# Parameters from ScalarE's queue, tokens by halves of grid columns, and two projections woven into the token transposes

## The chip, the cores and the metric

One core of one Trainium2 chip runs the whole layer. The metric is the device time of one execution in microseconds; three runs of the kernel before gave 2355.53, 2355.92 and 2364.61 us (median 2355.92).

## The reference

One layer of a diffusion backbone over 1024 latent tokens (a grid of 16 rows by 64 columns) and 256 context tokens, width 1024, all in float32:

```
m = silu(c) @ w_ada + b_ada                       # six vectors; the first two are shift1 and scale1
u = x * (1 + scale1) + shift1                     # the same for the context with c_ctx
proj = u @ w_in                                   # 3088 columns: LRU x, LRU gate, q, k, v, g, decay rank 16
x_lru = centred_dwconv(x_lru)                     # 4 taps within a grid row
h = rglru_scan(x_lru), both directions            # in token order
o = gla_chunked(q, k, v), both directions         # tokens in column-major order of the grid
y = concat(h * gelu(gate), rmsnorm(o) * silu(g)) @ w_out
x = LN(alpha * x + gate1 * y)
h = modulate(x, shift2, scale2); top-4-of-32 clamped SwiGLU experts; x = LN(alpha * x + gate2 * moe(h))
```

## The kernel before

Each engine runs its own program and waits on semaphores. The work around the change is the first stage, some 75 us of 2352.

**Loads.** SyncE (SP) issues every load of this stage from one queue, in program order: ten small parameter rows into `prow` (helper `param`, L432), four pieces of 2 MB of `w_ada` (L446), the tokens `x` in two transfers of 2 MB, four tiles of 128 tokens each (L448 and L449), the context of 1 MB (L450), then three tiles of `w_in` of 512 KB (`proj_tile`, L457, into the ring `wring`), the LRU gate weights (L472), the first 1 MB piece of the second part of `w_ada` (L463), a broadcast of `b_ada`, and the v columns of `w_in` (L480).

**Modulation.** TensorE turns the parameter rows (L682), and VectorE copies them to `par`. ScalarE makes silu of both conditioning vectors (L1026). TensorE multiplies them with the four pieces of `w_ada` as each lands (L689, 16 matmul instructions each). ScalarE and VectorE copy the result to `arow1` (L1031, L1286), TensorE turns it (`turn_ada`, L698), and VectorE adds the bias and makes `ada1`, ready at L1292.

**Tokens.** TensorE transposes the tokens in 24 steps n (L710): 8 blocks of 128 channels for each of three groups of tokens (grid rows 0 to 7, grid rows 8 to 15, context). A step is four transposes (two for the context) into one of four PSUM banks; ScalarE takes the even steps (L1037) and VectorE the odd ones (L1298), which apply scale and shift and write `uT` in column-major order of the grid. `turn_ada` stands after the first four steps, since no bank is left by then.

**Projections.** `jobs` lists the projections; jobs 0, 1 and 2 are the first 128 LRU channels for columns 0 to 511 of `uT`, 512 to 1023, and the context. A job contracts 8 blocks of `uT` with a tile of `w_in` (L776); each of its 8 matmuls shows as two instructions in the trace. Job 0 needs all of `uT[:, :, 0:512]`, that is, the grid columns 0 to 31 of all 16 grid rows; with whole grid rows in each transfer, that needs both. TensorE waits for all 24 steps ahead of job 0.

**What follows.** ScalarE starts the convolution of each of the three jobs (L1109). VectorE adds the taps (L1423) for jobs 0 and 1 once job 1 has been started by ScalarE, then those of job 2. The first LRU gate matmul (L743) waits for them. From there a list `plan`, written out in program order for every engine, weaves gates, jobs and pieces of the second modulation together; nothing in it is tied to a time.

Of the kernel before, what the change touches and what calls it, by code (L numbers as in the profile page):

```python
# [20 lines left out]
P = 128  # L21
BANK = 512
# [15 lines left out]
def layer(nc, x, c, ctx, c_ctx, w_ada, b_ada, w_in, conv_w, conv_b, lru_wa, lru_ba, lru_wx, lru_bx,  # L38
          lru_lam, gla_wa, gla_ba, gla_norm_g, w_out, ln1_g, ln1_b, w_router, b_router, w_gate,
          b_gate, w_up, b_up, w_down, b_down, ln2_g, ln2_b, out):  # L40
    SEQ, D = x.shape[1], x.shape[2]
    CTX = ctx.shape[1]
    L = SEQ + CTX
    GRID_W = 64
    ROWS = SEQ // GRID_W
    KD = D // P
# [33 lines left out]
    with ctxs:  # L80
# [54 lines left out]
        prow = reg(O_L, P)  # L135
        xin = reg(O_QT, NT + NTC, D)
        uT = reg(O_U, KD, L)
        wv = reg(4096, KD, BANK)
        WRING = 3
        wring = [reg(O_W + 1024 * s, KD, P) for s in range(WRING)]  # L140
# [116 lines left out]
        ps = [psall[:, i * BANK:(i + 1) * BANK] for i in range(8)]  # L257
# [14 lines left out]
        d_par, d_lruw, d_bada, d_wv = sem("d_par"), sem("d_lruw"), sem("d_bada"), sem("d_wv")  # L272
# [3 lines left out]
        d_x = [sem(f"d_x{i}") for i in range(3)]  # L276
        d_win = [sem(f"d_win{i}") for i in range(WRING)]
        par_turned, par_ready, cs_ready = sem("par_turned"), sem("par_ready"), sem("cs_ready")
        ada_used, ada1_ready, adarow_done = sem("ada_used"), sem("ada1_ready"), sem("adarow_done")
        x_turned, uT_act, uT_dve = sem("x_turned"), sem("uT_act"), sem("uT_dve")  # L280
        proj_done, proj_act, proj_dve, conv_started = sem("proj_done"), sem("proj_act"), sem("proj_dve"), sem("conv_started")
# [44 lines left out]
        jobs = []  # L326
# [38 lines left out]

        def uT_in(n):
            v = ps[4 + n % 4]
            return v[:, :].rearrange("p (r w) -> p r w", w=GRID_W) if n < 16 else v[:, 0:CTX]

        def uT_out(n):  # L370
            return colmajor(uT[:, n % 8, 0:SEQ], 8 * (n // 8), 8) if n < 16 else uT[:, n % 8, SEQ:L]

        def grid_half(ap, seg):
            w0, w1 = seg[0] // ROWS, seg[1] // ROWS
# [4 lines left out]

        def half(ap):  # L380
            return ap[:, :].rearrange("p (w r) -> p w r", r=ROWS)

        def colmajor(ap, r0, nr):
            return ap.rearrange("p (w r) -> p r w", r=ROWS)[:, r0:r0 + nr, :]


        order = [[NCH + i for i in range(NCHC)] + list(range(NCH)),
                 [NCH + NCHC - 1 - i for i in range(NCHC)] + list(range(NCH))[::-1]]
# [34 lines left out]

        @block.sync
        def _(sp):
            def rows(src, n):
                return src.rearrange("(a b) -> a b", b=P) if n else src

            at = [0]

            def param(ap, n):
                sp.dma_start(prow[at[0]:at[0] + n, :], ap).then_inc(d_par, 16)  # L432
                at[0] += n

            param(c[0].rearrange("(a b) -> a b", b=P), 8)
            param(c_ctx.rearrange("(a b) -> a b", b=P), 8)
            param(b_ada[0, 0:2 * D].rearrange("(a b) -> a b", b=P), 16)
            param(conv_w[0].rearrange("t (a b) -> (t a) b", b=P), 16)
            param(conv_b[0].rearrange("(a b) -> a b", b=P), 4)
            for v in (lru_ba, lru_bx, lru_lam):  # L440
                param(v[0].rearrange("d (a b) -> (d a) b", b=P), 8)
            param(gla_ba[0].rearrange("d (a b) -> (d a) b", b=P), 4)
            param(gla_norm_g[0].rearrange("(a b) -> a b", b=P), 4)
            wada_v = w_ada[0].rearrange("(k p) n -> p k n", p=P)
            for j in range(4):
                sp.dma_start(wada1[j], wada_v[:, 2 * j:2 * j + 2, 0:4 * BANK]).then_inc(d_wada[j], 16)  # L446
            x_v = x[0].rearrange("(t p) d -> p t d", p=P)
            sp.dma_start(xin[:, 0:4], x_v[:, 0:4]).then_inc(d_x[0], 16)  # L448
            sp.dma_start(xin[:, 4:8], x_v[:, 4:8]).then_inc(d_x[1], 16)  # L449
            sp.dma_start(xin[:, 8:10], ctx[0].rearrange("(t p) d -> p t d", p=P)).then_inc(d_x[2], 16)  # L450
            win_v = w_in[0].rearrange("(k p) n -> p k n", p=P)

            def proj_tile(n):
# [8 lines left out]
                c0 = 2 * D + i * AS  # L462
                sp.dma_start(wada2, wada_v[:, :, c0:c0 + AS]).then_inc(d_adaw, 16)  # L463

            for n in range(WRING):
                proj_tile(n)
            sp.wait_ge(const_ready, 2)
            for d in range(2):
# [209 lines left out]
        def _(pe):  # L678
# [6 lines left out]
            for k in range(KD):  # L685
                if k % 2 == 0:
                    pe.wait_ge(d_wada[k // 2], 16)
                for j in range(4):
                    mm = pe.matmul(ps[1][32 * j:32 * j + 2, :], csil[:, k, :], wada1[k // 2][:, k % 2, j * BANK:(j + 1) * BANK],  # L689
                                   start=(k == 0), stop=(k == KD - 1), skip_group_check=True)  # L690
            mm.then_inc(ada_used, 1)

            def turn_ada():
                pe.wait_ge(arow1_ready, 4)
                for q in range(2 * KD):
                    j, m = q // 4, q % 4
                    r = slice(32 * j, 32 * j + 2)
                    mm = pe.transpose(ps[j][:, 2 * m:2 * m + 2], arow1[r, m * P:(m + 1) * P], ident[r, r])  # L698
                mm.then_inc(arow1_out, 1)

            n = 0
            for grp, (t0, t1) in enumerate(((0, 4), (4, 8), (8, 10))):
                pe.wait_ge(d_x[grp], 16)
                for k in range(KD):
                    if n == 4:
                        turn_ada()
                    if n >= 4:
                        pe.wait_ge((uT_act, uT_dve)[n % 2], (n - 4) // 2 + 1)
                    for i, t in enumerate(range(t0, t1)):
                        mm = pe.transpose(ps[4 + n % 4][:, i * P:(i + 1) * P], xin[:, t, k * P:(k + 1) * P], ident[:, :])  # L710
                    mm.then_inc(x_turned, 1)
                    n += 1

            pe.wait_ge(uT_act, 12)
            pe.wait_ge(uT_dve, 12)

            def decay_logits(pr, d):
                n = 3 * (2 * pr + d)
# [12 lines left out]
            for what, i in plan:  # L731
                if what in ("gate_r", "gate_i"):
                    g, (j, d) = what == "gate_i", (i // 2, i % 2)
                    e, cnt = freed[job_of["conv", j, segs_all[2]]]
                    pe.wait_ge((proj_act, proj_dve)[e], cnt)
                    if i == 0 and not g:
                        pe.wait_ge(d_lruw, 16 * 12)
                    for b, (s0, s1) in enumerate(segs_all):
                        if 2 * i + g:
                            pe.wait_ge(lru_sig, 3 * (2 * i + g - 1) + b + 1)  # L740
                            if b == 2 and 2 * i + g > 1:
                                pe.wait_ge(adarow_done, 2 * i + g - 1)
                        pe.matmul(ps[JB + b][:, 0:s1 - s0], lruw[:, (d * 2 + g) * JL + j, :], XL[:, j, s0:s1],  # L743
                                  start=True, stop=True).then_inc(lru_mm, 1)
                if what == "ada":
                    if i == 0:
                        continue
                    if i == 1:
                        pe.wait_ge(const_ready, 3)
                    pe.wait_ge(ada_summed, i)  # L750
                    pe.wait_ge(lru_sig, min(3 * i + 3, 12 * JL))
                    pe.matmul(ps[7][:, CTX:CTX + AS], ones[:, :], ada_sum, start=True, stop=True).then_inc(ada2_mm, 1)
                if what == "z":
                    decay_logits(0, i)
                if what != "job":
                    continue
                kind, j, seg, n = jobs[i]
                if i >= JB:
                    e, cnt = freed[i - JB]
                    pe.wait_ge((proj_act, proj_dve)[e], cnt)  # L760
                if kind == "v":
                    pe.wait_ge(d_wv, 16)
                    for k in range(KD):
                        mm = pe.matmul(ps[i % JB][:, :], uT[:, k, j * P:(j + 1) * P], wv[:, k, :], start=(k == 0), stop=(k == KD - 1))  # L764
                else:
                    w = tiles[n][3]
                    if i == 0 or jobs[i - 1][3] != n:
                        pe.wait_ge(d_win[n % WRING], 16 * (n // WRING + 1))
                    if kind == "alow":
                        for kk in range(2):  # L770
                            for q in range(4):
                                k = 2 * q + kk
                                mm = pe.matmul(ps[i % JB][32 * q:32 * q + w, 0:seg[1] - seg[0]], wring[n % WRING][:, k, 0:w],
                                               uT[:, k, seg[0]:seg[1]], start=(kk == 0), stop=(kk == 1), skip_group_check=True)
                    for k in range(KD if kind != "alow" else 0):
                        mm = pe.matmul(ps[i % JB][0:w, 0:seg[1] - seg[0]], wring[n % WRING][:, k, 0:w],  # L776
                                       uT[:, k, seg[0]:seg[1]], start=(k == 0), stop=(k == KD - 1))
                mm.then_inc(proj_done, 1)
# [243 lines left out]
        @block.scalar  # L1022
        def _(act):
            ch = Chain(act, ach)
            act.wait_ge(par_ready, 1)
            act.activation(csil[:, :, :], par[:, 0:2 * KD].rearrange("p (a k) -> p k a", a=2), ACT.Silu).then_inc(cs_ready, 1)  # L1026
            act.wait_ge(par_ready, 2)
# [5 lines left out]
            for n in range(0, 24, 2):  # L1033
                grp, k = n // 8, n % 8
# [979 lines left out]
```

## Time and profile before

| what | value |
|---|---|
| median of the three runs | 2355.92 us |
| span of the profiled execution | 2352.5 us |
| TensorE busy | 2191.9 us, 93% |
| VectorE, ScalarE, GpSimd busy | 43%, 20%, 19% |
| HBM traffic of the whole span | 218 GB/s |
| first projection matmul starts | 48.86 us |
| first LRU gate matmul starts | 72.95 us |

The page gives the profiled execution's span, from its first to its last instruction; that execution has no device time of its own beside it, and the median of the runs is 3.4 us above the span. In timelines the first number is the start in microseconds from the span's start, the second the duration of the group; in brackets stands the idle time ahead of it and what ended it.

### The profile page before, as it was taken

What the parts mean: (1) busy time and instruction counts of PE and PEld (TensorE: products, weight loads), DVE (VectorE), ACT (ScalarE), POOL (GpSimd) and SP (SyncE); (2) the same over time, 40 slices, a digit from 0 to 9 for tenths busy, and PEclk for the clock granted to TensorE, in tenths of its full rate; (3) what the DMA queues carried; (4) which work ended last, traced back from release to release, by engine and by line L of the source; (5) the groups of instructions that cost most, each with busy time, mean ns of one, the idle gap of its engine ahead of it and who ended that gap; (6) DMA issues with size and microseconds to landing.
All of it is one profiled execution on the core that took longest, in us unless ns stands there. A gap on an engine that the chain in (4) does not pass through costs nothing.

```text
span 2352.5 us, 33568 instructions
## 1 busy us (share of the span) xinstructions
PE 2191.9 (93%) x9959; PEld 1018.7 (43%) x9960; DVE 1021.4 (43%) x1587; ACT 466.7 (20%) x624; POOL 444.8 (19%) x417
## 2 busy tenths in 40 slices
PE   5889999879968999999999899999999999999995
PEld 3444444464544444443443344444443444444442
DVE  3575754465775243444334243423253333222235
ACT  2334434331220111111111111111111111111113
POOL 0010100001231122222222132312213222122110
PEclk9989999889968999999999999999999999999997
DMA  8222221012252776889489999747899558897644
GB/s 330 84 67 69 89 72 36 1 73 84 89 214 91 240 296 213 298 291 400 135 284 399 355 354 407 256 158 246 297 376 349 204 174 297 291 324 240 214 128 154
DMA packets 168969, 510.55 MB, mean 217 GB/s; under 512 B 16434, under 2 KB 51002, under 8 KB 167770
## 3 DMA queue, kind: packets, MB, share of 16 engines
q1 hardware_dynamic: 153802, 474.25, 53.9%
q0 software_dynamic: 15120, 35.67, 6.9%
q8 instruction: 30, 0.49, 0.1%
q14 instruction: 17, 0.14, 0.0%
HBM read 480.51 MB, written 31.46 MB: 218 GB/s over the span
## 4 chain that ended last, share of the span: by engine, by line
PE 85%; DVE 7%; DMA 3%; issue 2%; ACT 1%; SPq 1%; DVEq 0%; POOL 0%; POOLq 0%
PE psall L605 27%; PE psall L633 14%; PE psall L609 10%; PE psall L776 10%; PE psall L637 5%; PE psall L614 4%; PE psall L764 3%; PE psall L887 2%; PE psall L881 2%; DMA arena<-in_w_down_dram 2%; PE psall L674 1%; PE psall L743 1%; DMA arena<-in_x_dram 1%; PE psall L642 1%; DVE arena L1423 1%
## 5 line engine op out<-in xcount | busy, mean ns | idle before, releaser
L605 PE MATMUL psall<-arena 128*128 128x512 f32 x1472 | 645.7, 597 | 27.5 <-issue 22.3
L605 PEld LDWEIGHTS psall<-arena 128*128 128x128 f32 x1472 | 278.6, 191 | 373.0 <-issue 373.0
L633 PE MATMUL psall<-arena 128*128 128x512 f32 x736 | 323.5, 598 | 4.8 <-DVE arena L1792 3.2
L609 PE MATMUL psall<-arena 128*64 128x512 f32 x1152 | 258.5, 600 | 8.9 <-DVE arena L1629 3.7
L1618 DVE STREAM_TRANSPOSE arena<-arena 128x1024 f32<-128x1024 f32 x49 | 61.0, 1246 | 453.6 <-PE psall L605 276.5
L776 PE MATMUL psall<-arena 128*128 128x512 f32 (+1 forms) x608 | 246.5, 563 | 0.7 <-ACT arena L1037 0.7
L633 PEld LDWEIGHTS psall<-arena 128*128 128x128 f32 x736 | 139.5, 191 | 183.3 <-issue 183.3
L1217 ACT COPY arena<-psall 128x512 f32<-128x512 f32 x49 | 28.7, 586 | 792.1 <-PE psall L674 792.1
L1792 DVE COPY arena<-psall 128x512 f32<-128x512 f32 x49 | 33.9, 692 | 323.3 <-PE psall L674 323.1
L776 PEld LDWEIGHTS psall<-arena 128*128 128x128 f32 x608 | 116.5, 192 | 120.6 <-issue 116.3
L1220 ACT ACTIVATE arena<-arena 128x1024 f32<-128x1024 f32 x49 | 51.8, 1057 | 582.5 <-DVE arena L1626 582.5
L1607 DVE TENSOR_TENSOR arena<-psall,arena 32x256 f32<-32x256 f32 (+2 forms) x123 | 79.8, 649 | 191.8 <-PE psall L633 147.7
L1893 POOL DMA_INDIRECT arena<-h_rows,lruw x144 | 147.0, 1021 | 83.0 <-POOL lruw L1886 39.4
L609 PEld LDWEIGHTS psall<-arena 128*64 128x64 f32 x1152 | 83.7, 138 | 167.4 <-issue 167.4
L637 PE MATMUL psall<-arena 128*64 128x512 f32 x576 | 128.6, 595 | 8.0 <-DMA arena<-in_w_down_dram 7.4
L1886 POOL COPY lruw<-arena 128x4 int32 (+1 forms) x48 | 9.2, 191 | 631.0 <-DVE arena L1618 602.5
L614 PE MATMUL psall<-arena 128*32 128x256 f32 x2048 | 117.3, 381 | 2.5 <-issue 1.4
L1907 POOL DMA_INDIRECT stream_rows<-arena,lruw x57 | 92.9, 1630 | 93.9 <-DMA stream_rows<-arena,lruw 42.2
L1612 DVE SCALAR_TENSOR_TENSOR arena<-arena,lruw,adarow 32x256 f32<-32x256 f32 (+2 forms) x123 | 90.9, 739 | 6.7
L614 PEld LDWEIGHTS psall<-arena 128*32 128x32 f32 x2048 | 64.1, 110 | 60.3 <-issue 22.9
L1626 DVE TENSOR_TENSOR arena<-psall,arena 32x256 f32<-32x256 f32 (+2 forms) x123 | 78.0, 634 | 14.0 <-PE psall L605 13.0
L637 PEld LDWEIGHTS psall<-arena 128*64 128x64 f32 x576 | 41.6, 137 | 91.6 <-issue 91.6
(319 smaller groups left out, 2098.6 us busy)
## 6 DMA issues: line engine op xcount, KB each, us to landing
arena<-in_w_gate_dram SPq DMA_DIRECT2D x128, 1024.0 KB, 6.5
arena<-in_w_up_dram SPq DMA_DIRECT2D x128, 1024.0 KB, 8.6
arena<-in_w_down_dram SPq DMA_DIRECT2D x128, 1024.0 KB, 8.9
arena<-in_w_ada_dram SPq DMA_DIRECT2D x16, 1024.0 KB, 5.3
arena<-in_w_ada_dram SPq DMA_DIRECT2D x4, 2048.0 KB, 14.2
arena<-in_w_in_dram SPq DMA_DIRECT2D x16, 512.0 KB, 4.0
arena<-in_x_dram SPq DMA_DIRECT2D x2, 2048.0 KB, 28.4
arena<-in_w_out_dram SPq DMA_DIRECT2D x1, 4096.0 KB, 14.1
```

The lines of the kernel that those rows point to most:

```text
L605: mm = pe.matmul(ps[2 * g + s], xT[:, k, :], w[:, s * BANK:(s + 1) * BANK], start=(k == 0), stop=(k == KD - 1))
L609: mm = pe.matmul(ps[2 * g][HT * j:HT * j + HT, :], xT[:, k, 0:HT], w[:, j * BANK:(j + 1) * BANK], start=(k == 0), stop=(k == KD - 1), skip ...
L614: mm = pe.matmul(ps[2 * g + 1][QR * j:QR * j + QR, 0:QW], xT[:, k, r], w[:, j * QW:(j + 1) * QW], start=(k == 0), stop=(k == KD - 1), skip ...
L633: mm = pe.matmul(ps[6 + s], aT[:, k, :], w[:, s * BANK:(s + 1) * BANK], start=(k == 0), stop=(k == KD - 1))
L637: mm = pe.matmul(ps[6][HT * j:HT * j + HT, :], aT[:, k % 4, HT * (k // 4):HT * (k // 4) + HT], w[:, j * BANK:(j + 1) * BANK], start=(k == ...
L764: mm = pe.matmul(ps[i % JB][:, :], uT[:, k, j * P:(j + 1) * P], wv[:, k, :], start=(k == 0), stop=(k == KD - 1))
L776: mm = pe.matmul(ps[i % JB][0:w, 0:seg[1] - seg[0]], wring[n % WRING][:, k, 0:w], uT[:, k, seg[0]:seg[1]], start=(k == 0), stop=(k == KD - 1))
L1607: mm = dve.tensor_tensor(yb[p0:p1, c:c + n], psY[p0:p1, c:c + n], ebias[p0:p1, 2, b:b + n], ALU.add)
L1612: mm = dve.scalar_tensor_tensor(out=yb[p0:p1, c:c + n], in0=yb[p0:p1, c:c + n], scalar=(wcolq if c else wcol)[p0:p1], in1=adarow[p0:p1, 3, ...
L1626: mm = dve.tensor_tensor(gb[p0:p1, c:c + n], psG[p0:p1, c:c + n], ebias[p0:p1, 0, b:b + n], ALU.add)
L1893: pool.indirect_dma_start(out=xg[:, CW * t:CW * (t + 1)], out_offset=None, in_=h2_dram.rearrange("a (j n) -> (a j) n", n=CW), in_offset=ba ...
L1907: return pool.indirect_dma_start(out=to, out_offset=bass.IndirectOffsetOnAxis(ap=index, axis=0), in_=yb[:, cols], in_offset=None, bounds_c ...
```

## The change

Five things change, all ahead of the first LRU gate.

- The ten parameter rows are loaded from ScalarE's queue, not SP's. SP's first transfer is the first piece of `w_ada`.
- `x` is loaded in eight transfers of 512 KB, four for each half s. A transfer holds the grid rows 4i to 4i+3 and the grid columns 32s to 32s+31. Its source pattern has the counts 4 (rows), 32 (columns), 1024; its destination is 128 partitions by 1024.
- SP's order becomes: `w_ada`, `x` half 0, tile 0 of `w_in`, `x` half 1, context, tiles 1 and 2.
- `turn_ada` moves ahead of all token transposes.
- Steps 8 to 15 of the transposes alternate with the matmuls of job 0, two blocks behind, and steps 16 to 23 with those of job 1; job 2 follows. The main loop skips jobs 0 to 2.

```diff
         def uT_in(n):
             v = ps[4 + n % 4]
-            return v[:, :].rearrange("p (r w) -> p r w", w=GRID_W) if n < 16 else v[:, 0:CTX]
+            return v[:, :].rearrange("p (r w) -> p r w", w=GRID_W // 2) if n < 16 else v[:, 0:CTX]
 
         def uT_out(n):
-            return colmajor(uT[:, n % 8, 0:SEQ], 8 * (n // 8), 8) if n < 16 else uT[:, n % 8, SEQ:L]
+            if n >= 16:
+                return uT[:, n % 8, SEQ:L]
+            return uT[:, n % 8, BANK * (n // 8):BANK * (n // 8 + 1)].rearrange("p (w r) -> p r w", r=ROWS)
...
         @block.sync
         def _(sp):
-            param(c[0].rearrange("(a b) -> a b", b=P), 8)
...
             wada_v = w_ada[0].rearrange("(k p) n -> p k n", p=P)
             for j in range(4):
                 sp.dma_start(wada1[j], wada_v[:, 2 * j:2 * j + 2, 0:4 * BANK]).then_inc(d_wada[j], 16)
-            x_v = x[0].rearrange("(t p) d -> p t d", p=P)
-            sp.dma_start(xin[:, 0:4], x_v[:, 0:4]).then_inc(d_x[0], 16)
-            sp.dma_start(xin[:, 4:8], x_v[:, 4:8]).then_inc(d_x[1], 16)
-            sp.dma_start(xin[:, 8:10], ctx[0].rearrange("(t p) d -> p t d", p=P)).then_inc(d_x[2], 16)
+            x_v = x[0].rearrange("(i r s w) d -> s i r w d", i=4, r=4, s=2)
+
+            def grid_columns(s):
+                for i in range(4):
+                    sp.dma_start(xin[:, 4 * s + i], x_v[s, i]).then_inc(d_x[s], 16)
+
...
-            for n in range(WRING):
+            grid_columns(0)
+            proj_tile(0)
+            grid_columns(1)
+            sp.dma_start(xin[:, 8:10], ctx[0].rearrange("(t p) d -> p t d", p=P)).then_inc(d_x[2], 16)
+            for n in range(1, WRING):
                 proj_tile(n)
...
-            n = 0
+            turn_ada()
+
+            def conv_k(i, k):
+                seg = jobs[i][2]
+                if k == 0:
+                    pe.wait_ge(uT_act, 4 * i + 4)
+                    pe.wait_ge(uT_dve, 4 * i + 4)
+                    if i == 0:
+                        pe.wait_ge(d_win[0], 16)
+                mm = pe.matmul(ps[i][:, 0:seg[1] - seg[0]], wring[0][:, k, :], uT[:, k, seg[0]:seg[1]],
+                               start=(k == 0), stop=(k == KD - 1))
+                if k == KD - 1:
+                    mm.then_inc(proj_done, 1)
+
             for grp, (t0, t1) in enumerate(((0, 4), (4, 8), (8, 10))):
-                pe.wait_ge(d_x[grp], 16)
+                pe.wait_ge(d_x[grp], 16 * (4 if grp < 2 else 1))
                 for k in range(KD):
-                    if n == 4:
-                        turn_ada()
+                    n = KD * grp + k
                     if n >= 4:
                         pe.wait_ge((uT_act, uT_dve)[n % 2], (n - 4) // 2 + 1)
                     for i, t in enumerate(range(t0, t1)):
                         mm = pe.transpose(ps[4 + n % 4][:, i * P:(i + 1) * P], xin[:, t, k * P:(k + 1) * P], ident[:, :])
                     mm.then_inc(x_turned, 1)
-                    n += 1
-
-            pe.wait_ge(uT_act, 12)
-            pe.wait_ge(uT_dve, 12)
+                    if grp and k >= 2:
+                        conv_k(grp - 1, k - 2)
+                for k in range(KD - 2 if grp else KD, KD):
+                    conv_k(grp - 1, k)
+            for k in range(KD):
+                conv_k(2, k)
...
-                if what != "job":
+                if what != "job" or i < 3:
                     continue
...
         @block.scalar
         def _(act):
             ch = Chain(act, ach)
+            at = [0]
+
+            def param(ap, n):
+                act.dma_start(prow[at[0]:at[0] + n, :], ap).then_inc(d_par, 16)
+                at[0] += n
+
+            param(c[0].rearrange("(a b) -> a b", b=P), 8)
...
             act.wait_ge(par_ready, 1)
```

## Rows read from the trace of the kernel before

**Rows 1.** The page: span, TensorE's busy time, granted clock in 40 slices

```profile
span 2352.5 us, 33568 instructions
PE 2191.9 (93%) x9959; PEld 1018.7 (43%) x9960; DVE 1021.4 (43%) x1587; ACT 466.7 (20%) x624; POOL 444.8 (19%) x417
...
PEclk9989999889968999999999999999999999999997
```

**Rows 2.** The chain that ended last, in order of time: start, us, what

```profile
6.59 25.40 DMA arena<-in_x_dram
48.86 13.99 PE psall L776 x32
```

**Rows 3.** Timeline of SP's queue: start, duration of issuing

```profile
0.83 0.39 SPq L432 DMA_DIRECT2D arena<-in_c_dram  x1
...
4.49 2.06 SPq L446 DMA_DIRECT2D arena<-in_w_ada_dram  x4
6.59 0.52 SPq L448 DMA_DIRECT2D arena<-in_x_dram  x1
7.15 6.92 SPq L449 DMA_DIRECT2D arena<-in_x_dram  x1
...
23.72 17.27 SPq L457 DMA_DIRECT2D arena<-in_w_in_dram  x3
```

**Rows 4.** Timeline, 8 to 49 us: modulation and token transposes

```profile
8.19 0.40 PE L682 MATMUL psall<-ident,arena 84*128 84x84 f32 x1 [8.19 <-POOL ident L1841]
...
21.93 3.45 PE L689 MATMUL psall<-arena,csil 128*2 128x512 f32 x16 [3.08 <-DMA arena<-in_w_ada_dram]
...
26.91 1.90 PE L689 MATMUL psall<-arena,csil 128*2 128x512 f32 x16 [1.54 <-DMA arena<-in_w_ada_dram]
...
32.04 3.56 PE L710 MATMUL psall<-ident,arena 128*128 128x128 f32 x16 [3.23 <-DMA arena<-in_x_dram]
...
35.53 0.45 PE L698 MATMUL psall<-ident,adarow 2*128 2x2 f32 x16
...
36.70 3.25 ACT L1037 ACTIVATE arena<-psall,ada 128x512 f32<-128x512 f32 x3 [6.64 <-DVE ada L1292]
...
37.96 10.22 PE L710 MATMUL psall<-ident,arena 128*128 128x128 f32 x64 [1.99 <-ACT arena L1037]
...
48.86 11.40 PE L776 MATMUL psall<-arena 128*128 128x512 f32 x26 [0.69 <-ACT arena L1037]
```

**Rows 5.** Timeline, 56 to 73 us: from job 0 to the first LRU gate

```profile
56.06 1.22 ACT L1109 ACTIVATE arena<-psall,par 128x512 f32<-128x512 f32 x1 [7.69 <-PE psall L776]
62.87 1.22 ACT L1109 ACTIVATE arena<-psall,par 128x512 f32<-128x512 f32 x1 [5.58 <-PE psall L776]
64.24 6.93 DVE L1423 SCALAR_TENSOR_TENSOR arena<-psall,par,arena 128x512 f32<-128x512 f32 x6 [15.48 <-ACT arena L1109]
...
66.33 0.56 ACT L1109 ACTIVATE arena<-psall,par 128x256 f32<-128x256 f32 x1 [2.23 <-PE psall L776]
71.32 1.52 DVE L1423 SCALAR_TENSOR_TENSOR arena<-psall,par,arena 128x254 f32<-128x254 f32 x3 [0.15 <-DVE arena L1423]
72.95 4.06 PE L743 MATMUL psall<-arena,lruw 128*128 128x512 f32 x6 [6.67 <-DVEq L1425]
```

**Rows 6.** Stretches of 2 us: busy and count by engine, clock, DMA share, GB/s

```profile
32.00:34.00 2.00, 1.96 (x9) 1.96 (x10) 0.00 (x0) 0.00 (x0) 0.00 (x0) 0.50 1.02 408
...
40.00:42.00 2.00, 2.00 (x11) 2.00 (x10) 1.40 (x2) 1.38 (x2) 0.00 (x0) 0.50 1.16 292
...
44.00:46.00 2.00, 2.00 (x16) 1.40 (x14) 2.00 (x3) 2.00 (x4) 0.00 (x0) 1.00 0.81 170
```

**Rows 7.** DMA packets of three stretches: 1.5 to 2.1, 2.54 to 3.0, 27 to 32 us

```profile
DMA packets 16, 0.00 MB, mean 7 GB/s; under 512 B 8, under 2 KB 16, under 8 KB 16
...
DMA packets 32, 0.01 MB, mean 18 GB/s; under 512 B 16, under 2 KB 32, under 8 KB 32
...
DMA packets 517, 2.05 MB, mean 410 GB/s; under 512 B 16, under 2 KB 16, under 8 KB 517
```

More of the change, by code:

```diff
@@ L381, in half @@
             return ap[:, :].rearrange("p (w r) -> p w r", r=ROWS)
-        def colmajor(ap, r0, nr):
-            return ap.rearrange("p (w r) -> p r w", r=ROWS)[:, r0:r0 + nr, :]
         order = [[NCH + i for i in range(NCHC)] + list(range(NCH)),
@@ L425, in _ @@
         def _(sp):
[L426 to L433, printed above, removed]
-            param(c[0].rearrange("(a b) -> a b", b=P), 8)
[L436 to L443, printed above, removed]
             wada_v = w_ada[0].rearrange("(k p) n -> p k n", p=P)
@@ L1024, in _ @@
             ch = Chain(act, ach)
+            at = [0]
[3 more added lines that the diff above has]
+            param(c[0].rearrange("(a b) -> a b", b=P), 8)
+            param(c_ctx.rearrange("(a b) -> a b", b=P), 8)
+            param(b_ada[0, 0:2 * D].rearrange("(a b) -> a b", b=P), 16)
+            param(conv_w[0].rearrange("t (a b) -> (t a) b", b=P), 16)
+            param(conv_b[0].rearrange("(a b) -> a b", b=P), 4)
+            for v in (lru_ba, lru_bx, lru_lam):
+                param(v[0].rearrange("d (a b) -> (d a) b", b=P), 8)
+            param(gla_ba[0].rearrange("d (a b) -> (d a) b", b=P), 4)
+            param(gla_norm_g[0].rearrange("(a b) -> a b", b=P), 4)
             act.wait_ge(par_ready, 1)
```

## The prediction

> **What bounds the kernel now.** I read the page first. TensorE is busy for 93% of the span and its clock is near full in all but a few slices [rows 1]. The change touches only the first 75 us, so the question is what sets the moment at which the first LRU gate starts, and whether what follows moves with it. The chain in order of time answers the first part: up to 32 us it is the transfer of `x`, from 48.86 us the matmuls of jobs 0 and 1 [rows 2]. The timeline fills in the middle. The four pieces of `w_ada` land one behind the other; TensorE starts on the third at 21.93 and the fourth at 26.91 us. The first half of `x` lands at 32.04, the bias and scale are ready at 36.70, and the transposes end near 48.2 [rows 4]. All 16 DMA engines are busy meanwhile: share 1.02 and 408 GB/s [rows 6]. Then come job 0, ready for ScalarE at 56.06, job 1 at 62.87 and job 2 at 66.33, the taps from 64.24 to 72.84, and the gate at 72.95 [rows 5]. VectorE has nothing to do before ScalarE has started job 1, so the end of job 1 sets the gate: 72.95 - 62.87 = 10.08 us, of which nothing changes in the diff. Behind the gate every engine follows one written list by semaphores; no timer or load from outside runs along with it. So I count a shift of job 1's end in full, as a shift of the whole kernel.
>
> **SP's queue without the parameters.** SP's first `w_ada` issue is at 4.49 us and its first of all at 0.83 [rows 3]. Ten issues leave, 3.66 us. The pieces land one after the other, so the last is there at 26.91 - 3.66 = 23.25 us. The ten now stand ahead of ScalarE's work, which at this time is only the silu of their own result; queued behind them are ScalarE's first two activations, and TensorE's `w_ada` matmuls wait for those. TensorE turned the parameters at 8.19 when GpSimd's identity was ready, not when they had landed [rows 4], so some of their landing is covered. If the queue of 8 MB of weights held them up wholly, to 23.25 us, four pieces at 1.9 to 3.45 us each [rows 4] would end at 31 to 37 us. That is free only if tokens come later still, which is the point below.
>
> **`turn_ada` ahead of the tokens.** The matmuls of the last piece take 1.9 us, the copies and the turn add what lay between them before: 28.8 to 30.3 for the copies, and 35.53 to 36.70 for turn and bias [rows 4]. Bias and scale are there at about 23.25 + 1.9 + 1.5 + 1.2 = 27.9 us, 8.8 us earlier than before. With tokens landing at 28.4 (32.04 - 3.66) this would pay at once.
>
> **The transfer of `x`.** This is the step that decides. Before, half of `x` was one transfer with 128 partitions outermost on both sides; it took 32.04 - 26.91 = 5.13 us on all 16 engines [rows 4, 6]. Now each piece has a source of 4 rows by 32 columns. No transfer of before has this shape, so I look at how transfers were shared out. Each ends with small packets under 512 B. The first parameter, 8 rows, has 8 packets of data and 8 small ones; the third, 16 rows, has 16 and 16; the half of `x`, 512 rows of 4 KB, has only 16 small ones to its 501 of data in the stretch [rows 7]. The small packets are as many as the outermost count where that is 8 or 16, and 16 where it is 128: I read them as one signature of each engine that took part. A transfer whose outermost count is 4 would then run on 4 engines, all of its 128 rows of 4 KB on them. The bounds are 5.13 us for a half if the pieces spread over all 16 engines, and 5.13 x 16/4 = 20.5 us if four engines carry them. I take 20.5: in the three transfers whose share can be read, the count follows the outermost dimension, and the source's is now 4.
>
> The Trainium skill says the same as a rule, in "DMA: Bandwidth & Descriptors", section "Why a DMA increments its semaphore by 16 and not by 1": the engine count is the largest number up to 16 that divides the outermost count of both patterns, and on the hardware queues it is always the lowest-numbered engines. By that rule it is 4 here, the same four for all eight pieces; the 8, 16 and 16 of the rows agree with it, and no row here has two sides that differ. By the sentence on the lowest-numbered engines the eight pieces do not run beside each other.
>
> So: half 0 from 23.25 to 43.8 us; tile 0 of `w_in`, 0.52 MB at the 292 GB/s of its kind [rows 6], 1.8 us, to 45.6; half 1 to 66.1 us. The context and the two tiles behind it come by about 72.5, the gate weights, the next 1 MB of `w_ada` and the v columns after that; SP took 17.27 us over three tiles because its queue was full [rows 3], and it will stand longer now, but the first of these is wanted only by the gate near 97 us.
>
> **Transposes and jobs 0 to 2.** Half 0's eight steps run from 43.8 to about 49 and are hidden under the wait for half 1. From 66.1: 32 transposes at 0.11 us at full clock (0.22 us is what 16 took in 3.56 us at clock 0.50 [rows 4, 6]; at clock 1.00, 16 in 2.00 us, with waits [rows 6]) are 3.5 us, and job 0 is 62.87 - 56.06 = 6.8 us [rows 5]: 10.3 us. TensorE comes from 17 us of idleness, as it came from idleness at 32.04 and at 37.96, and both times ran some 3.3 to 4 us at clock 0.50 [rows 6]; half of that is lost, 1.8 us. Job 0 ends at 78.2. Then 16 transposes and job 1: 1.8 + 6.8 = 8.6 us, to 86.8. ScalarE and VectorE need 1.2 us for a step each and take turns, so a pair of steps, 2.6 us on TensorE, covers them; if interleaving hindered the weight loads by 0.1 us at each of 32 changes it would add 3 us, and where transposes and turns met before there was no gap [rows 4]. I take nothing for it. Before, job 1 was ready for ScalarE at 62.87. **Sum: 86.8 - 62.9 = 23.9 us later.** The gate moves to 96.9. The profiled span becomes 2352.5 + 23.9 = 2376.4; the median of the runs was 3.4 us above its span, so I say 2355.9 + 23.9 = 2379.8, and 2379.5 as the number.
>
> **Rivals.** (a) *The pieces use all 16 engines,* because the 128 partitions of the other side are what is cut, or because each piece takes other engines than the last. Then half 0 is there at 28.4, its steps last until 34.9, tile 0 comes at 30.2 and half 1 at 35.3. From there 10.3 + 1.8 + 8.6 = 20.7 us give job 1's end at 56.0: 6.9 us earlier, 2349.0. The 128 rows outermost before speak for it; the counts of small packets against. This is the case on the other side. It decides as soon as a half takes less than about 8.6 us, where job 1 ends at 62.9 as before: 23.25 + 1.8 + 20.7 = 45.75, and two halves may use 17.1 us. It needs no other change. (b) *Four engines, but each of them faster alone,* since what they shared, the memory, is now free: at 10% more, 3.7 us less in two halves, 2376. Against it: at 408 GB/s the busy share was already 1.02, that is, each engine was busy all the time [rows 6]. (c) *Four engines, and the pieces don't follow each other without gaps:* one issue of `x` took 0.52 us [rows 3]; eight such gaps are 4.2 us, 2384. (d) *Parameters late from ScalarE's queue.* In the forecast this is hidden until 43.8 us. With (a) it would bring bias and scale at up to 40 rather than 27.9, push half 0's steps to 45 and job 1's end to about 64: 1 us slower than before, 2357. Both queues run on the same engines, and 84 rows of 512 B are little, so I give it next to nothing.
>
> The Trainium skill ("DMA: Bandwidth & Descriptors", "Issuing engines are not separate DMA queues") says that transfers from several engines interleave on the same 16 and that only issue time is saved; the 3.66 us above are that issue time, and no row here shows two hardware queues side by side.
>
> **How the numbers follow.** Four engines with (b) and (c) as its edges: 0.86. Its own range takes off 3.7 us for (b), 1.8 for no stretch at half clock and some 3 for a phase later that falls more kindly (the runs of before lie further apart than that), and adds 4.2 for the gaps of (c), 3 for interleaving and 1.8 for a second stretch at half clock: 2371 to 2388. (a) 0.11, (d) 0.01, anything else 0.02. A difference of 0.5%, 11.8 us, is about what this measurement can tell. The likeliest case is 23.6 us slower, 1.0%, and lies beyond it with its whole own range; (a) and (d) lie within. Faster by more needs 5 us over what (a) gives. For 8 in 10 the range can leave out (a) but needs nearly all of the likeliest: 2368 to 2389.
>
> **What would show it.** In the profile after: eight transfers of `x`, with 128 packets of 4 KB and 4 small ones each; a stretch from about 24 to 66 us with a DMA share near 0.25 and some 105 GB/s, broken by tile 0; TensorE idle from about 49 to 66; the steps of half 0 starting near 43.8 and of half 1 near 66.1; the first `w_ada` issue at 0.8 and the last piece at 23.3; `turn_ada` near 27; job 1 ready near 87 and the gate near 97, with the same 10.1 us between. If half 0 starts near 28, (a) holds. The forecast is wrong if the share in that stretch stays near 1, or if a load behind `x` is what the gate or job 3 waits for, which would make it slower still.

## The result, and where the profile after puts it

Four runs of the changed kernel take 2388.12 to 2390.06 us, median 2389.29; the kernel before, measured beside it, has a median of 2359.02. The ratio is 1.0125, with a 95% interval of 1.0106 to 1.0144: **slower by about 30 us**. Spans and runs of the kernel before scatter by several microseconds, those of the change by two; where a few microseconds matter, the starts of single instructions say more than the total.

The page of the changed kernel: span, TensorE's busy time, TensorE's and the DMA engines' busy tenths and the granted clock in 40 slices of 59.7 us.

```profile
span 2386.4 us, 33576 instructions
PE 2194.1 (92%) x9959; PEld 1021.4 (43%) x9960; DVE 1020.0 (43%) x1587; ACT 468.0 (20%) x624; POOL 446.2 (19%) x417
...
PE   3689999969987999999999899999999999999995
...
PEclk7899999979987999999999999999999999999998
DMA  6421231011232677799669999846899648897644
```

TensorE does the same work (2194.1 us against 2191.9 [rows 1]) in a span that is 34 us longer. Its first slice falls to 3 tenths: it waits there.

The timeline of the changed kernel, the rows that answer to [rows 3], [rows 4] and [rows 5]: start, duration, and the idle time ahead with what ended it.

```profile
0.82 2.19 SPq L426 DMA_DIRECT2D arena<-in_w_ada_dram  x4
...
3.05 22.55 SPq L431 DMA_DIRECT2D arena<-in_x_dram  x4
...
12.20 0.37 PE L668 MATMUL psall<-ident,arena 84*128 84x84 f32 x1 [12.20 <-DMA arena<-in_gla_norm_g_dram]
...
24.17 3.19 PE L675 MATMUL psall<-arena,csil 128*2 128x512 f32 x16 [3.32 <-DMA arena<-in_w_ada_dram]
...
29.84 0.17 DVE L1307 TENSOR_SCALAR ada<-ada 128x16 f32<-128x16 f32 x1
46.41 6.39 PE L708 MATMUL psall<-ident,arena 128*128 128x128 f32 x32 [17.08 <-DMA arena<-in_x_dram]
...
71.91 2.82 PE L708 MATMUL psall<-ident,arena 128*128 128x128 f32 x12 [19.11 <-DMA arena<-in_x_dram]
...
93.07 1.23 ACT L1124 ACTIVATE arena<-psall,par 128x512 f32<-128x512 f32 x1 [1.97 <-PE psall L696]
...
103.17 4.08 PE L743 MATMUL psall<-arena,lruw 128*128 128x512 f32 x6 [6.68 <-DVEq L1440]
```

The bias and scale are ready at 30.0 us, but the first half of `x` comes at 46.4 and the second at 71.9. Twice TensorE stands for 17 and 19 us, and both times a DMA of `x` ends the wait. Job 1 is ready at 93.07 (before 62.87 [rows 5]), the gate starts at 103.17 (before 72.95): 30.2 us later, with the same 10.1 us between the two.

The chain of each kernel shows that this shift is carried unchanged. First the kernel before, then the changed one: start, duration, what.

```profile
338.90 96.13 PE psall L776 x224
...
711.14 15.69 PE psall L605 x32
```

```profile
26.16 17.00 SPq L431
46.36 25.51 DMA arena<-in_x_dram
369.16 96.13 PE psall L776 x224
741.38 15.69 PE psall L591 x32
```

369.16 - 338.90 = 30.3 us and 741.38 - 711.14 = 30.2 us. The two profiled spans differ by 33.9 us. The other 3.7 us arise behind 711 us, in the expert stage, which the change does not touch. The 30.2 us are what the change costs.

How the transfer of `x` runs is seen in two stretches of the changed kernel, the first with `x` alone, the second with the context beside it: length, busy time and count of PE, PEld, DVE, ACT, POOL, then the clock, the share of the 16 DMA engines and GB/s.

```profile
32.00:44.00 12.00, 0.00 (x0) 0.00 (x0) 0.00 (x0) 0.00 (x0) 0.00 (x0) 0.50 0.26 104
...
56.00:58.00 2.00, 0.00 (x0) 0.00 (x0) 0.00 (x0) 0.00 (x0) 0.00 (x0) 0.50 0.97 250
```

With `x` alone, a share of 0.26 is four engines of 16, at 104 GB/s, a quarter of the 408 of [rows 6]. And the packets of one piece, 35.6 to 40.7 us:

```profile
DMA packets 132, 0.52 MB, mean 103 GB/s; under 512 B 4, under 2 KB 4, under 8 KB 132
```

128 packets of data and 4 small ones for one transfer, where one transfer of `x` before, a whole half, had 16 small ones [rows 7].

### The profile page after: what moved, and what is told of

It is laid out like the page before. It is cut to its first block, busy times and chain, and to the rows that moved or that the text cites. A ratio compares the mean times of both kernels' runs of the same rounds, so it can differ in the third digit from the quotient of the medians.

```text
span 2386.4 us, 33576 instructions
## 1 busy us (share of the span) xinstructions
PE 2194.1 (92%) x9959; PEld 1021.4 (43%) x9960; DVE 1020.0 (43%) x1587; ACT 468.0 (20%) x624; POOL 446.2 (19%) x417
## 4 chain that ended last, share of the span: by engine, by line
PE 84%; DVE 7%; DMA 3%; SPq 3%; issue 2%; ACT 1%; DVEq 0%; another core or an unknown queue 0%; POOLq 0%; POOL 0%
PE psall L591 26%; PE psall L619 13%; PE psall L595 10%; PE psall L776 9%; PE psall L600 5%; PE psall L623 5%; PE psall L764 3%; PE psall L887 2%; PE psall L881 2%; SPq L431 2%; DMA arena<-in_w_down_dram 2%; PE psall L660 1%; PE psall L743 1%; PE psall L628 1%; DMA arena<-in_x_dram 1%
## 5 line engine op out<-in xcount | busy, mean ns | idle before, releaser
L591 PEld LDWEIGHTS psall<-arena 128*128 128x128 f32 x1472 | 278.7, 191 | 373.0 <-issue 373.0
L776 PE MATMUL psall<-arena 128*128 128x512 f32 (+1 forms) x560 | 229.1, 566 | 0.0
L619 PEld LDWEIGHTS psall<-arena 128*128 128x128 f32 x736 | 139.5, 191 | 183.5 <-issue 183.5
L1807 DVE COPY arena<-psall 128x512 f32<-128x512 f32 x49 | 33.9, 692 | 322.5 <-PE psall L660 322.3
L1908 POOL DMA_INDIRECT arena<-h_rows,lruw x144 | 147.4, 1024 | 83.0 <-POOL lruw L1901 39.4
L595 PEld LDWEIGHTS psall<-arena 128*64 128x64 f32 x1152 | 83.6, 138 | 167.5 <-issue 167.5
L776 PEld LDWEIGHTS psall<-arena 128*128 128x128 f32 x560 | 107.4, 192 | 111.7 <-issue 108.6
L600 PEld LDWEIGHTS psall<-arena 128*32 128x32 f32 x2048 | 66.1, 110 | 63.2 <-issue 26.8
L1951 POOL PARTITION_BROADCAST arena<-adarow x31 | 75.4, 2431 | 33.7 <-issue 21.9
```

The source lines that it names most:

```text
L591: mm = pe.matmul(ps[2 * g + s], xT[:, k, :], w[:, s * BANK:(s + 1) * BANK], start=(k == 0), stop=(k == KD - 1))
L595: mm = pe.matmul(ps[2 * g][HT * j:HT * j + HT, :], xT[:, k, 0:HT], w[:, j * BANK:(j + 1) * BANK], start=(k == 0), stop=(k == KD - 1), skip ...
L600: mm = pe.matmul(ps[2 * g + 1][QR * j:QR * j + QR, 0:QW], xT[:, k, r], w[:, j * QW:(j + 1) * QW], start=(k == 0), stop=(k == KD - 1), skip ...
L619: mm = pe.matmul(ps[6 + s], aT[:, k, :], w[:, s * BANK:(s + 1) * BANK], start=(k == 0), stop=(k == KD - 1))
L1908: pool.indirect_dma_start(out=xg[:, CW * t:CW * (t + 1)], out_offset=None, in_=h2_dram.rearrange("a (j n) -> (a j) n", n=CW), in_offset=ba ...
L1951: pool.partition_broadcast(ebias[:, 0:2].rearrange("p a n -> p (a n)"), brow[:, 0:2 * D]).then_inc(bias_spread, 16)
```

## The experiments

Ratios are against the kernel before, run on the same chip, with 95% intervals. "Wide" is the change with another source pattern. The diffs show the lines that matter; wait counts and helpers that had to follow are left out.

**Wide: 32 columns outermost, 4 rows behind.**

```diff
-            x_v = x[0].rearrange("(i r s w) d -> s i r w d", i=4, r=4, s=2)
+            x_v = x[0].rearrange("(i r s w) d -> s i w r d", i=4, r=4, s=2)
...
-            return v[:, :].rearrange("p (r w) -> p r w", w=GRID_W // 2) if n < 16 else v[:, 0:CTX]
+            return v[:, :].rearrange("p (i w r) -> p i w r", i=4, r=4) if n < 16 else v[:, 0:CTX]
...
-            return uT[:, n % 8, BANK * (n // 8):BANK * (n // 8 + 1)].rearrange("p (w r) -> p r w", r=ROWS)
+            return uT[:, n % 8, BANK * (n // 8):BANK * (n // 8 + 1)].rearrange("p (w i r) -> p i w r", i=4, r=4)
```

> Same rows of x in the same eight 512 KB transfers, but 32 columns outermost in the source pattern, not 4 rows. Theory (engines follow the outermost count): 16 engines carry each piece, half 0 lands near 29, half 1 near 36, job 1 ends near 57, and the kernel takes 6 to 7 us less than before, ratio 0.997. Rival (the pieces are slow for another reason: 4 KB rows taken with gaps from memory, or eight transfers with a fixed cost each): share 0.26 stays, ratio 1.0125 as with the change.

Ratio 0.9976 (0.9967 to 0.9986), 5.7 us faster than before. The stretch 24 to 28 us of the wide form, then its timeline:

```profile
24.00:28.00 4.00, 2.73 (x16) 0.27 (x8) 1.19 (x2) 1.15 (x2) 0.00 (x0) 0.58 1.02 402
```

```profile
29.06 6.52 PE L708 MATMUL psall<-ident,arena 128*128 128x128 f32 x32 [0.18 <-DMA arena<-in_x_dram]
...
36.73 1.53 PE L708 MATMUL psall<-ident,arena 128*128 128x128 f32 x12 [1.16 <-DMA arena<-in_x_dram]
37.43 1.65 ACT L1052 ACTIVATE arena<-psall,ada 128x512 f32<-128x512 f32 x2 [1.47 <-PE psall L708]
...
56.00 1.22 ACT L1124 ACTIVATE arena<-psall,par 128x512 f32<-128x512 f32 x1 [1.96 <-PE psall L696]
...
66.09 3.84 PE L743 MATMUL psall<-arena,lruw 128*128 128x512 f32 x6 [6.68 <-DVEq L1440]
```

The bytes, the eight transfers and the 4 KB rows are the same. What differs is the order of the counts, and with it the partition in which a row lands and the layout in which ScalarE and VectorE read and write. The share goes from 0.26 to 1.02, and the whole loss is gone. Half 0 is hardly waited for any more (0.18 us). The rival falls: the change takes 32 neighbouring rows in a run where the wide form has a gap behind each row, so gaps in memory had not cost it, nor had the number of transfers.

**Two rows a transfer.** The same source order, with the transfers cut in two; outermost count 2.

```diff
-                    sp.dma_start(xin[:, 4 * s + i], x_v[s, i]).then_inc(d_x[s], 16)
+                    for r in (0, 2):
+                        sp.dma_start(xin[32 * r:32 * r + 64, 4 * s + i], x_v[s, i, r:r + 2]).then_inc(d_x[s], 16)
```

> The source order of the change, each transfer cut in two of two grid rows (64 partitions, 256 KB, 16 transfers): outermost count 2. Theory: 2 engines, share near 0.13 and some 52 GB/s, a half in 41 us and more, half 1 near 112 to 118, the kernel 40 to 46 us longer than the change, ratio 1.029 to 1.032. Rival (fixed cost for each transfer, or 4 KB rows): between the change and the one-row form, share near 0.26.

Ratio 1.0305 (1.0287 to 1.0323). The stretch 32 to 40 us:

```profile
32.00:40.00 8.00, 0.00 (x0) 0.00 (x0) 0.00 (x0) 0.00 (x0) 0.00 (x0) 0.50 0.13 52
```

Half 0 was there at 67.23, half 1 at 111.64 us. A share of 0.13 is two engines. With outermost counts of 32, 4 and 2 the rates are 402, 104 and 52 GB/s: the rate follows the count step by step, and the theory stands.

**One row a transfer.** Outermost count 32 on both sides, 32 transfers of 128 KB into 32 partitions each.

```diff
-                    sp.dma_start(xin[:, 4 * s + i], x_v[s, i]).then_inc(d_x[s], 16)
+                    for r in range(4):
+                        sp.dma_start(xin[32 * r:32 * r + 32, 4 * s + i], x_v[s, i, r]).then_inc(d_x[s], 16)
```

> The source order of the change, each transfer cut into four of one grid row each (32 partitions, 128 KB, 32 transfers): outermost count 32 on both sides. Theory: 16 engines again, share near 1, about the time of the wide form (ratio 0.997), if 32 issues of some 0.4 us stay ahead of the data. Rival (a fixed cost for each transfer): four times as many transfers are slower than the change, ratio over 1.0125.

Ratio 1.0024 (1.0015 to 1.0033): 16 engines and far faster than the change, but not as fast as wide; half 0 came at 33.85 and half 1 at 46.34. The share was full and the rate was not, in the stretch 24 to 30 us:

```profile
24.00:30.00 6.00, 3.35 (x32) 0.85 (x32) 1.84 (x5) 1.15 (x2) 0.00 (x0) 0.62 1.04 231
```

A busy share of 1.04 at 231 GB/s means that each packet took some 1.8 times as long as at 402. Both expectations missed: the theory was right on the engines and said nothing about the narrow destination. Source order and layout are those of the change here, so what brings the 16 engines back is the outermost count and not the new layout of the wide form.

**64 partitions a transfer.** The wide form with 2 rows behind 32 columns, 16 transfers of 256 KB.

```diff
-            x_v = x[0].rearrange("(i r s w) d -> s i w r d", i=4, r=4, s=2)
+            x_v = x[0].rearrange("(j r s w) d -> s j w r d", j=8, r=2, s=2)
...
-                for i in range(4):
-                    sp.dma_start(xin[:, 4 * s + i], x_v[s, i]).then_inc(d_x[s], 16)
+                for j in range(8):
+                    h = 64 * (j % 2)
+                    sp.dma_start(xin[h:h + 64, 4 * s + j // 2], x_v[s, j]).then_inc(d_x[s], 16)
```

> Sixteen transfers of 256 KB, each 32 columns by 2 rows into 64 partitions, 32 outermost. The one-row form moved 227 GB/s at a busy share of 1.1. Theory A (a transfer into 32 partitions goes at about half rate since its 16 engines write into few partitions, and 64 are less narrow): packets of x between the two forms or at full rate, 230 to 400 GB/s, half 1 between 36.7 and 46. Theory B (a fixed cost of each small transfer): half 1 near 40, halfway. At 350 GB/s and more the number of partitions matters only below 64.

Ratio 1.0020 (1.0011 to 1.0029); half 0 at 34.86, half 1 at 46.92 us, just outside what theory A allowed and far from theory B's 40. The stretch 24 to 30 us:

```profile
24.00:30.00 6.00, 3.59 (x16) 0.40 (x16) 0.70 (x2) 0.71 (x2) 0.00 (x0) 0.57 1.02 229
```

229 GB/s with half as many transfers as the 231 of the one-row form: a fixed cost for each transfer is excluded. 32 or 64 partitions go at the same rate, 128 at 402, so 64 are no less narrow than 32, against the guess in theory A. The width of the destination is what is left as the cause; why it halves the rate no run here shows.

**The other loads ahead of `x`.**

```diff
-            grid_columns(0)
-            proj_tile(0)
-            grid_columns(1)
+            for n in range(WRING):
+                proj_tile(n)
             sp.dma_start(xin[:, 8:10], ctx[0].rearrange("(t p) d -> p t d", p=P)).then_inc(d_x[2], 16)
-            for n in range(1, WRING):
-                proj_tile(n)
+            grid_columns(0)
+            grid_columns(1)
```

> The change with the three tiles of w_in and the context issued ahead of both halves of x, so nothing else moves while x does. Theory (the halves took 22 to 25 us, not 20.5, because x packets go slower while other engines carry tiles and context): each half takes 20.5 us, half 0 lands near 52, half 1 near 73, time as with the change within 2 us. Rival (gaps between the pieces): halves of 23 and 25 us again, half 1 near 79, 6 us slower than the change.

Ratio 1.0150 (1.0132 to 1.0168). The gate starts at 106.53, 3.4 us later than in the change, where within 2 was expected. Half 0 was there at 53.62, half 1 at 74.87: 21.3 us for half 1, where the change has 25.5 from half to half, 1.8 of them tile 0 by the forecast's price. Half 0 still shared its start with the loads ahead of it, so its 22 us say little. This speaks for the theory on half 1 and is unclear on half 0.

**`x` alone.**

```diff
             grid_columns(0)
-            proj_tile(0)
             grid_columns(1)
+            sp.wait_ge(d_x[1], 16 * 4)
             sp.dma_start(xin[:, 8:10], ctx[0].rearrange("(t p) d -> p t d", p=P)).then_inc(d_x[2], 16)
-            for n in range(1, WRING):
+            for n in range(WRING):
                 proj_tile(n)
```

> The change with both halves of x back to back and the context and all three tiles held until half 1 has landed, so four engines work and the other twelve rest. Theory (x packets take 162 ns alone, 200 to 290 ns beside transfers on the other engines, and that is what made the halves 5.8 us longer than forecast): half 0 lands near 44.2 and half 1 near 64.7, 20.5 us each, against 46.41 and 71.91 with the change (of which 1.8 are tile 0). Rival (eight pieces each lose half a microsecond or more whatever runs beside them): half 0 near 46.4, half 1 near 69. The time itself: 1 to 6 us under the change, since tile 0 and the context come late in exchange, ratio 1.010 to 1.013.

Ratio 1.0139 (1.0116 to 1.0162), no gain in time, where 1 to 6 us were expected: tile 0 now came at 72.56 and job 1 was ready at 93.54, against 93.07. The transfers are what it was for; the stretch 24 to 44 us and the starts of the transposes:

```profile
24.00:44.00 20.00, 3.88 (x32) 0.77 (x32) 1.91 (x5) 1.15 (x2) 0.00 (x0) 0.59 0.26 102
```

```profile
45.25 6.67 PE L708 MATMUL psall<-ident,arena 128*128 128x128 f32 x32 [15.50 <-DMA arena<-in_x_dram]
...
65.57 2.82 PE L708 MATMUL psall<-ident,arena 128*128 128x128 f32 x12 [13.64 <-DMA arena<-in_x_dram]
```

Half 1 took 65.57 - 45.25 = 20.3 us, with the pieces one behind the other: the pieces have no gaps. Half 0 came at 45.25, 1.2 us before the change's 46.41 and 1.0 after the 44.2 expected.

What slows `x` in the change is seen from 27 to 31 us, where tile 0 moves beside half 0. Packets of `x` have 4 KB, those of tile 0 512 B, so they can be told apart. First the change, then `x` alone, the same 4 us:

```profile
DMA packets 825, 0.67 MB, mean 167 GB/s; under 512 B 16, under 2 KB 754, under 8 KB 825
```

```profile
DMA packets 104, 0.41 MB, mean 102 GB/s; under 512 B 4, under 2 KB 4, under 8 KB 104
```

That is 825 - 754 = 71 packets of `x` beside tile 0 and 104 - 4 = 100 alone: `x` moves at 0.7 of its rate. The change between 56 and 58 us, with the context on the other engines, agrees: at a share of 0.97 and 250 GB/s (row above) each busy engine moves about 16 GB/s on the average, against 25 when four work alone (104 / (16 x 0.26)). So the theory holds: a load slows when other loads move on the remaining engines. By what they hinder each other, these runs do not show.

**Wide without the weave.** All transposes, then jobs 0 to 2.

```diff
-                    if grp and k >= 2:
-                        conv_k(grp - 1, k - 2)
-                for k in range(KD - 2 if grp else KD, KD):
-                    conv_k(grp - 1, k)
-            for k in range(KD):
-                conv_k(2, k)
+            for i in range(3):
+                for k in range(KD):
+                    conv_k(i, k)
```

> The wide form with all 80 transposes first and then jobs 0 to 2. Theory (the weave is worth only the time in which TensorE would wait for ScalarE and VectorE between transposes): 1 to 3 us slower than the wide form, ratio 0.998 to 0.999. Rival (the weave is where the wide form's gain comes from): as slow as before or slower, ratio 1.000 and more.

Ratio 0.9987 (0.9977 to 0.9997); the gate starts at 66.95, against 66.09. The weave is worth 0.9 us at the gate; the ratios differ by 0.0011, some 2.6 us, with intervals that overlap. It does not carry the gain of the wide form.

**Only the parameters moved.** The kernel before, with the ten rows issued by ScalarE.

```diff
-                sp.dma_start(prow[at[0]:at[0] + n, :], ap).then_inc(d_par, 16)
+                act.dma_start(prow[at[0]:at[0] + n, :], ap).then_inc(d_par, 16)
```

> The kernel before with the ten parameter rows on ScalarE's queue and nothing else. Theory (issue time alone, as far as the weights land earlier: 2.7 us in the changed kernel, not 3.66): first LRU gate near 70, 2 to 3.7 us faster, ratio 0.9985 to 0.999. Rival (parameters late and hence the matmuls of w_ada): no gain, ratio 1.000.

Ratio 0.9986 (0.9977 to 0.9995). Job 1 is ready at 60.00 and the gate starts at 70.10: 2.9 us earlier, some 40% of the wide form's 6.9, from one move.

**Wide, with tile 0 behind half 1.**

```diff
             grid_columns(0)
-            proj_tile(0)
             grid_columns(1)
+            proj_tile(0)
```

> The wide form with tile 0 of w_in behind half 1 of x. Theory (half 1 is what TensorE waits for at 36.7, tile 0 is not wanted before 38): half 1 1 to 1.8 us earlier, job 1's end about 1 us earlier, ratio 0.997 against 0.9976. Rival (tile 0 is then late instead): no gain or 1 us slower than the wide form.

Ratio 0.9972 (0.9960 to 0.9984). Half 1 at 35.14 (36.73), gate at 65.03 (66.09): 1.1 us at the gate. It is the earliest gate of all; the totals of this and the wide form cannot be told apart.

## Why the prediction came out as it did

**The mechanism that decides was right.** The decisive step, four engines instead of 16 for each piece of `x`, is shown by the share of 0.26, by 4 small packets to 128, and by the forms with 32 and 2 outermost. TensorE was idle where it was said to be, between the halves. By the Trainium skill, "DMA: Bandwidth & Descriptors", section "Why a DMA increments its semaphore by 16 and not by 1", a transfer runs on the largest number of engines up to 16 that divides the outermost counts of both sides; the traces agree with it for outermost counts of 4 and 2 on one side (shares 0.26 and 0.13). The same section says that on the hardware queues these are the lowest-numbered engines. The traces here do not number the engines, but they fit one fixed set: the share stayed at 0.26 with further pieces of `x` in the queue.

**The size was short by 6 us.** Job 1's end was put at 86.8 and came at 93.07, 30.2 us later than before and not 23.9. By the terms of the sum:

- *The last piece of weights at 23.25.* TensorE started on it at 24.17, 2.7 us earlier than before and not 3.66, though SP's first issue did move from 4.49 to 0.82. The move of the parameters alone gives 2.9 us at the gate. In the other forms that start in this way TensorE took up the last piece between 23.64 and 25.61, so a part of the 0.9 us is scatter; the rest stays open.
- *Half 0 from 23.25 to 43.8.* It came at 46.41, 2.6 us late: 0.9 from the start, the rest from the transfer, which took 22.2 us from TensorE's start on the last piece, against 20.9 with `x` alone (45.25 - 24.32).
- *Half 1 at 66.1, 22.3 behind half 0 with tile 0 between.* It was 25.5, 3.2 us more. Alone a half takes 20.3 us, and with the 1.8 for tile 0 that leaves 3.4. The forecast's 20.5 was the price of a transfer with nothing beside it, but the context and tiles 1 and 2 ran at that time on the twelve free engines, as tile 0 had beside half 0. The forecast took these engines as neither helping nor hindering. This is the term that was mis-sized. In rival (c) the same 4 us had been put down to gaps between the pieces; the run with `x` alone shows that there are none.
- *Groups 1 and 2 with jobs 0 and 1, 20.7 us.* Measured 93.07 - 71.91 = 21.2, a stretch at half clock included (granted clock 0.52 from 72 to 76 us, row below). The weave cost no extra weight loads: 9960 before and after.
- *The same 10.1 us to the gate, and a full carry.* 103.17 - 93.07 = 10.1; 30.2 us at 338.9 and at 711 us.

The range was written as a time, 2368 to 2389, and counted from a median of 2355.9. The measured median of 2389.3 us lies 0.3 us above its edge, but a fourth run had put the kernel before at 2359.0; the ratio makes 2355.9 x 1.0125 = 2385.4 of it, inside. Either way the total lies near the upper edge, since no edge of the range stood for this contention.

**Rival (a)** was priced at job 1's end at 56.0 and 6.9 us of gain. The wide form is that case made real: 56.00, the gate 6.9 us earlier, the total 5.7 us. That the price came out to the tenth is luck, two errors that cancelled: the halves came 0.7 and 1.4 us later than it said, and the steps behind them took 56.00 - 36.73 = 19.3 us rather than 20.7. The clock makes that difference. Here is first the change behind its half 1, then the wide form, columns as above:

```profile
72.00:76.00 4.00, 4.00 (x14) 3.09 (x15) 1.14 (x1) 2.43 (x2) 0.00 (x0) 0.52 0.58 167
```

```profile
36.00:40.00 4.00, 3.27 (x20) 2.48 (x21) 1.64 (x3) 1.55 (x2) 0.00 (x0) 1.00 1.08 335
```

TensorE had idled 19 us ahead of half 1 in the change and 1.2 us in the wide form, and the first 12 transposes of half 1 took 2.82 us there and 1.53 here. From the fourth step of that half on both run alike, which starts here in the change and then in the wide form:

```profile
76.04 0.60 PE L708 MATMUL psall<-ident,arena 128*128 128x128 f32 x4
```

```profile
38.96 0.60 PE L708 MATMUL psall<-ident,arena 128*128 128x128 f32 x4
```

From there to job 1 it is 93.07 - 76.04 and 56.00 - 38.96, 17.0 us in both. The forecast had charged (a) with the same 1.8 us at half clock.

**Rival (d)**, parameters late: they were ready to be turned at 12.2 rather than 8.2 us, and it cost nothing there, as said: the pieces of weights that had waited were worked off by 21 us, before the last landed. Of rival (b), engines faster alone, there is no sign: 25 GB/s each in four, 408 / (16 x 1.02) = 25 in sixteen.

## What to carry to other kernels

When a load is re-ordered, read the outermost count of both sides of its access pattern first: here it decided on how many DMA engines the load ran (16, 4 and 2 for counts of 32, 4 and 2), and putting 4 in front cost a factor of 4 in time while the row length stayed as it was. The same reordering with the long dimension in front (here the 32 columns) turned 30 us of loss into 6 us of gain, to which the move of the parameters alone contributes some 3 and the weave some 1. In a profile the sign is a DMA share that stands at a simple fraction (0.26, 0.13) while the engine that waits names that load.

## What the hardware showed that had not been expected

- A load into 32 or 64 partitions moves at 231 and 229 GB/s with all 16 engines busy (share 1.04 and 1.02); into 128 partitions it is 402. A full share is therefore no proof of full rate.
- DMA engines slow each other: `x` on four engines moved 71 packets in 4 us beside tile 0 on the others, and 100 alone.
- With the weights' transfers starting at 0.8 rather than 4.5 us, GpSimd's making of the identity (at 7.86 before, idle for 6.83 us ahead of it) came at 11.34 in the changed kernel and at 10.68 with only the parameters moved. What GpSimd waits for there, the profile does not name, and that the transfers delay it is not shown.
- The layout of the wide form made ScalarE's modulation of a 128x512 step 0.78 us instead of 1.22, and VectorE's 0.81 instead of 1.14: it writes runs of four neighbouring elements to `uT`, where the change writes single elements 16 apart. It is the layout and not the transfers: the one-row form, with 16 engines and the layout of the change, has 1.22, and the form with 64 partitions, which writes runs of two, has 0.79, in this order:

```profile
35.06 1.22 ACT L1053 ACTIVATE arena<-psall,ada 128x512 f32<-128x512 f32 x1 [6.61 <-PE psall L709]
```

```profile
36.07 0.79 ACT L1053 ACTIVATE arena<-psall,ada 128x512 f32<-128x512 f32 x1 [5.63 <-PE psall L709]
```

It gave no time here: TensorE took 17.0 us for the same stretch with the long steps of the change and with the short ones of the wide form.
